# One contraction loop for three row chunks of a unit of input weights

## The diff under test

The three chunks of a unit no longer run one after the other. All three banks are taken first; then for each contraction tile the high weight tile meets the three chunks' high parts and their low parts, and the low weight tile the three high parts, so that successive matmuls write three banks in turn. The three banks come full behind the last contraction tile. In the last gate unit the four `gate_rows` stand behind all chunks; the first gate unit waits for all chunks' rows before it begins.

```diff
-            def columns(phase, l, u, ch, n):
-                b = pe_takes(pe, l, phase, n)
-                sl = slice(ch * CH, (ch + 1) * CH)
+            def columns(phase, l, u):
+                banks = [pe_takes(pe, l, phase, 3 * u + ch) for ch in range(NCH)]
                 for k in range(KF):
-                    ins = three_pass(PS[:, b, 0:CH], ws[:, u % 2, 0, k, :], ws[:, u % 2, 1, k, :], XH[:, k, sl],
-                                     XL[:, k, sl], k == 0, k == KF - 1)
-                ins.then_inc(bank_full[b], 1)
+                    wh, wl = ws[:, u % 2, 0, k, :], ws[:, u % 2, 1, k, :]
+                    for x in (XH, XL):
+                        for ch in range(NCH):
+                            mm(PS[:, banks[ch], 0:CH], wh, x[:, k, ch * CH:(ch + 1) * CH],
+                               start=(k == 0 and x is XH), stop=False)
+                    for ch in range(NCH):
+                        ins = mm(PS[:, banks[ch], 0:CH], wl, XH[:, k, ch * CH:(ch + 1) * CH], start=False,
+                                 stop=(k == KF - 1))
+                        if k == KF - 1:
+                            ins.then_inc(bank_full[banks[ch]], 1)
             for u in range(10):
                 pe.wait_ge(S("split_low"), split_k[("feat", l, u)] + 1)
-                for ch in range(NCH):
-                    columns("feat", l, u, ch, 3 * u + ch)
+                columns("feat", l, u)
...
-                    for ch in range(NCH):
-                        if u == 0:
-                            if ch == 0:
-                                pe.wait_ge(S("xn_back"), 64 * (l + 1))
+                    if u == 0:
+                        pe.wait_ge(S("xn_back"), 64 * (l + 1))
+                        for ch in range(NCH):
                             pe.wait_ge(S(f"xn_back{ch}"), 16 * (l + 1))
-                        columns("gate", l, u, ch, 3 * u + ch)
-                        if u == 3 * KF - 1:
-                            gate_rows(ch)
+                    columns("gate", l, u)
                     if u == 3 * KF - 1:
-                        gate_rows(3)
+                        for n in range(4):
+                            gate_rows(n)
```

## The computation

```python
xn = _rmsnorm(h, w['norm_g']) * (1.0 + scale) + shift
a_in, a_z, b_in, b_z, q_lat, kv_lat, k_rope, c_z, g_all = _split_cols(xn @ w['w_in'])
ya = (_fourier_mix(a_in) * silu(a_z)) @ w['w_br_a']
yb = (_pool_mix(b_in, ...) * silu(b_z)) @ w['w_br_b']
...
yc = (o * silu(c_z)) @ w['w_br_c']          # o: attention
g = sigmoid(g_all).reshape(B, L, 3, D)
y = g[:, :, 0] * ya + g[:, :, 1] * yb + g[:, :, 2] * yc
h_new = h + gate * (y @ w['w_out'])
```

## Baseline

| | |
|---|---|
| Median of three runs | 2453.55 us (2453.13 to 2454.72) |
| Span of the profiled execution | 2451.3 us |
| PE busy | 2321.9 us (95%), 14077 matmuls |
| PE weight loads busy | 2071.9 us (85%) |
| DVE / ACT / POOL busy | 1049.2 / 820.6 / 587.3 us |
| Matmuls of the units (high by high, high by low, low by high) | 1632 of each, mean 345, 335 and 335 ns |
| Waits of TensorE for the diagonals | 20.7 us in 5 waits, the longest 5.6 us |

### One profiled run, no edit

The page is one execution under the profiler, slowest core; times in us unless marked ns, Lnnn a source line. Parts: engine busy times, 40 slices in busy tenths (PEclk is TensorE's granted clock), DMA queues, the critical chain, the costliest instruction groups (busy, mean ns, idle before and its releaser), DMA issues.

```text
span 2451.3 us, 36854 instructions
## 1 busy us (share of the span) xinstructions
PE 2321.9 (95%) x14077; PEld 2071.9 (85%) x14077; DVE 1049.2 (43%) x2757; ACT 820.6 (33%) x2059; POOL 587.3 (24%) x479
## 2 busy tenths in 40 slices
PE   6899989999989999997999998999998999999898
PEld 5899858888888888885989995888888888888798
DVE  3320367777734454546141106777775010101413
ACT  2411346666721111112052212666665111111211
POOL 1211121211122222224432113111211222322433
PEclk8999999999999999998999999999999999999899
DMA  9611100000223233231454102000005111111031
GB/s 281 220 27 27 58 1 1 2 1 1 105 95 85 69 78 86 69 86 54 128 198 135 33 4 57 1 1 1 1 1 189 35 35 35 35 35 52 18 121 78
DMA packets 194334, 155.80 MB, mean 64 GB/s; under 512 B 6556, under 2 KB 185840, under 8 KB 193136
## 3 DMA queue, kind: packets, MB, share of 16 engines
q1 hardware_dynamic: 194160, 153.45, 20.5%
HBM read 124.95 MB, written 28.48 MB: 63 GB/s over the span
## 4 chain that ended last, share of the span: by engine, by line
PE 75%; DVE 7%; issue 2%; ACT 2%; POOL 1%; DMA 0%; DVEq 0%; POOLq 0%; SPq 0%; ACTq 0%
PE ps L1433 18%; PE ps L1435 18%; PE ps L1434 18%; PE ps L1682 10%; PE ps L1595 5%; PE ps L1572 3%; PE ps L1575 1%; DVE kT L1232 1%; DVE partmax L1285 1%; ACT kT L796 1%; DVE xn_low L1358 1%; PE ps L1599 1%; DVE diag L1352 1%; DVE mod_sums L1094 0%; ACT probsT L781 0%
## 5 line engine op out<-in xcount | busy, mean ns | idle before, releaser
L1433 PE MATMUL ps<-xn_high,split_ws 128*128 128x384 f32 x1632 | 562.6, 345 | 8.2 <-POOL split_ws L888 8.2
L1434 PE MATMUL ps<-xn_low,split_ws 128*128 128x384 f32 x1632 | 547.1, 335 | 0.0
L1435 PE MATMUL ps<-xn_high,split_ws 128*128 128x384 f32 x1632 | 547.0, 335 | 0.0
L1433 PEld LDWEIGHTS ps<-xn_high,split_ws 128*128 128x128 f32 x1632 | 307.9, 189 | 15.5 <-POOL split_ws L888 8.5
L1434 PEld LDWEIGHTS ps<-xn_low,split_ws 128*128 128x128 f32 x1632 | 307.9, 189 | 7.1 <-issue 1.0
L1433 PE MATMUL ps<-split_br,xn_high 128*128 128x256 f32 x1008 | 292.6, 290 | 18.7 <-POOL xn_low L895 10.7
L1435 PEld LDWEIGHTS ps<-xn_high,split_ws 128*128 128x128 f32 x1632 | 307.7, 189 | 0.0
L1435 PE MATMUL ps<-split_br,xn_low 128*128 128x256 f32 x1008 | 288.8, 287 | 0.0
L1434 PE MATMUL ps<-split_br,xn_high 128*128 128x256 f32 x1008 | 288.7, 286 | 0.0
L888 POOL TENSOR_TENSOR split_ws<-raw,split_ws 128x1024 fp32r<-128x1024 f32 x68 | 161.9, 2383 | 499.2 <-ACT split_ws L644 498.4
L1298 DVE TENSOR_TENSOR probsT<-ps,probsT 128x384 fp32r<-128x384 f32 x384 | 213.4, 556 | 110.0 <-ACT sum_inv_rows L783 76.1
(11 more groups left out here) (183 smaller groups left out, 3664.2 us busy)
## 6 DMA issues: line engine op xcount, KB each, us to landing
raw<-in_w_in SPq DMA_DIRECT2D x80, 512.0 KB, 4.9
raw<-in_w_mod SPq DMA_DIRECT2D x48, 512.0 KB, 5.3
park_high<-xn_high SPq DMA_DIRECT2D x6, 1536.0 KB, 6.1
park_low<-xn_low SPq DMA_DIRECT2D x6, 1536.0 KB, 10.6
xn_high<-park_high SPq DMA_DIRECT2D x2, 4608.0 KB, 14.5
rows<-in_x_sample SPq DMA_DIRECT2D x16, 512.0 KB, 7.1
raw<-in_w_out SPq DMA_DIRECT2D x16, 512.0 KB, 6.1
rows_mid<-rows SPq DMA_DIRECT2D x9, 512.0 KB, 2.6
```

The source lines that it names most:

```text
L1433: mm(out, wh, xh, start=first, stop=False)
L1434: mm(out, wh, xl, start=False, stop=False)
L1435: return mm(out, wl, xh, start=False, stop=last)
```

## Timing with the edit

Run time stayed within half a per cent, up by 0.43%.

The changed kernel takes 2463.07 us (median of four runs, 2461.65 to 2463.44) against 2453.34 us before in the same measurement. The ratio is 1.0043, 95% interval 1.0029 to 1.0057: about 10 us slower, between 7 and 14 us. The profiled executions span 2461.5 and 2451.3 us, 10.2 us apart.

What follows compares the result with a forecast made beforehand. TensorE was taken to bound the kernel where the change acts, its matmuls gapless in feature and gate units. Terms 8.0 + 2.0 + 1.0 = 11 us slower gave 2464.5 us, between 2455 and 2473, chance 0.78 slower.

Steps and rivals of the forecast that it cites:

- The units themselves keep their time: Inside feature and gate units: matmul pitch stays 0.17 us, so the 72 matmuls of a unit still take about 12.5 us.
- Three banks full at once hide behind the branch matmuls: Behind most units: three sigmoids, about 1.5 us, hide under branch matmuls of 1.8 us or more.
- The last gate unit of layer 1: First chunk ends 46 matmuls later; its chain has no slack, so TensorE's wait grows by 8.0 us.
- Which link holds that chain: Layer 1's last gate unit: sigmoid, weight splits, high parts, low parts, diagonals and gate-row matmuls, no slack, 8.0 us lost.
- Layer 0: Last gate unit: sigmoid 8.0 us later moves the high parts from near 1117.2 to 1119.2, 2.0 us lost.
- The feature units: Behind them ScalarE has two more bank reads after the end, perhaps 0.5 us a layer, 1.0 in the sum.
- The rival: Repeated weights or rotating banks shorten the pitch over 4,896 matmuls: 24 us less, 2440 us; chance 0.12 faster by over 0.2%.

## Afterwards

### Why the prediction came out right, and which terms did not

The main cause is the late first sigmoid in the last gate unit of each layer. With that unit alone changed the kernel took 2462.99 us, with that unit alone put back 2451.01 us, against 2451.59 us before. The forecast was 2464.5 us, and 2463.07 us was measured. The place of the loss and its cause were right; that the sizes agree so well is in part luck, as the third, fourth and last points below show.

- **The units themselves keep their time: right.** The matmuls start 0.173 us apart in both kernels, whether the weight tile repeats or changes and whichever bank is written. Each matmul still has its own weight load, 14,077 of both. The Trainium skill's "TensorE: Matmul & The Clock Gate", section "Step-by-step: what each phase is for", says that the load of the next weights runs while the present matmul streams; the trace agrees, as loads and matmuls are each busy for all of 122.0 us in one stretch of the feature units, with 705 matmuls in both kernels. A repeated tile therefore had no load time to save.
- **Three banks full at once hide behind the branch matmuls: right.** The three sigmoids ran back to back, 1.26 us from 2297.50, under branch matmuls that ran from 2297.64 until the next unit began at 2301.22. That is one of the shortest such stretches: it takes 3.6 us, where the forecast reckoned with 1.8 us or more, so there was twice the room. No wait of TensorE for a sigmoid stands in the trace.
- **The last gate unit of layer 1, forecast 8.0 us for a first sigmoid 46 matmuls later: right in size, it was 8.2 us.** The sigmoid started 12.6 us into the unit instead of 4.7, 8.0 us later. The distance from VectorE's first diagonal in that unit to the last branch matmuls grew from 25.4 to 33.6 us. The path behind the sigmoid was another than the forecast took, though (next point), and that it came out so near is luck: VectorE's first low parts began 19.5 us into the unit instead of 7.9, 11.6 us later, and 3.3 us of that came back, as they took 3.31 us instead of 5.13 and the last diagonals 2.35 us instead of 3.87.
- **Which link holds that chain: only partly right.** The forecast ran it over the sigmoid, the weight splits and the high parts of the merged rows, and did not reckon with the gate-row matmuls' new place. In the changed kernel the high parts are ready by 2319.1 us and VectorE reaches its low parts only at 2320.67 us: the chain there runs over the first gate rows, now behind the unit, and a set of diagonals that takes 5.09 us beside GpSimd, where it took 0.88 us before. Two runs part the links. With the chunks in turn and the gate rows behind them the kernel took 2454.88 us, 3 us more than before; with the one loop and the first gate rows inside it, 2469.05 us. So the late gate rows alone cost little and early ones don't help. The late sigmoid is enough by itself: in the second of these runs the chain did run over the sigmoid and the high parts, the sigmoid was 9.7 us later in layer 1 than before, and the distance grew by 9.5 us. In the changed kernel it also starts the 18 us of GpSimd's work beside which VectorE is slow.
- **Layer 0, forecast 2.0 us: too small, it was 2.8 us.** The high parts start 2.0 us later in the unit, as computed (1120.02 against 1117.18 us, less the 0.83 us by which VectorE's first diagonal began later). But the chain runs over the gate rows here too: the high parts are ready by 1123.0 and VectorE reaches its low parts only at 1124.56, behind a set of diagonals of 5.10 us that the term left out.
- **The feature units, forecast 1.0 us behind them: the size was right, the place wrong.** Behind them ScalarE's two extra reads ran beside the transposes: in layer 0 these began 0.17 us later than before (278.39 against 278.22 us), and some 15 us on it was still 0.17 us. The cost is ahead of them. The first feature unit takes three banks at once and TensorE waits for ScalarE's last reads, 1.0 us in two waits; every kernel with the one loop in the feature units shows it, and neither the kernel before nor the one with only the last gate unit changed does. It is too little for the measured times to tell.
- **A term outside the forecast: how fast TensorE comes back behind its last waits.** In layer 1 before, the granted clock averaged 0.60 in the first 4.8 us of the last branch matmuls, the first 3.4 us of it at 0.50, the lower level of 1.2 GHz; after, it averaged 0.82 in the first 3.5 us and then 1.00. From the start of the branch matmuls to VectorE's first product it was 4.76 us before and 3.46 after in layer 1, 4.76 and 3.95 in layer 0: 2.1 us less in all. That the change gives them back is not shown. With the last gate unit put back, and so with the old order in it, the same stretches took 4.11 and 3.62 us, 1.8 us less than before: one order strays from execution to execution by about as much.

The sum by the two profiled executions: 0.8 us ahead of the last unit of layer 0, 2.8 in it, 0.5 between, 8.2 in the last unit of layer 1, less the 2.1 us of the quicker restarts: 10.2 us, the difference of the two spans. Of the 0.8 and 0.5 us, the waits ahead of the feature units are 1.0 us; the rest is no more than one execution strays from another. At the first of these two places the kernel with only the last unit put back was 0.7 us behind the kernel before and the one with chunks in turn and late gate rows 0.0 us, though both have the one loop up to there. The 2.1 us are no more than that either. Without them and that rest, the two tails and the waits come to 12.0 us, 1 us above the forecast of 11 us, most of it the layer 0 term. The measured difference, 9.7 us with an interval of 7 to 14 us, cannot tell the two apart.

The rival, a pitch shorter by 24 us in all from repeated weights or rotating banks, is ruled out: the pitch stayed at 0.173 us, and the kernel with only the last gate unit of each layer put back, which keeps the one loop in 66 of its 68 units, took 0.9994 of the time before, interval 0.9985 to 1.0003.

### What to carry to other kernels

Sharing a stationary tile between successive matmuls is worth nothing where each of them still loads it and the loads already hide under the streaming; look at the start-to-start distance across a repeated tile in the old trace first. A loop order that finishes several outputs together delays the first of them by the others' work, here by 8 us: ask which consumer starts on the first output, and keep the old order in the one unit where a long tail hangs on it. In a tail of several engines, ask which link starts the others: the early sigmoid gave 8 us back with the gate rows still late, and early gate rows gave nothing back with the sigmoid still late.

### What the runs showed of the hardware beyond this

Four diagonals of 128 x 128 on VectorE take 0.87 us with GpSimd idle and 3.9 to 5.3 us while GpSimd writes splits (4.70 us for 2) or low parts (13.39 us for 12, 1.1 us each). The Trainium skill's "SBUF — State Buffer", section "Who interferes with whom", says that VectorE and GpSimd share a pair of ports that one instruction holds to its end while the other waits, and lists tensor_scalar among those that can take it, where their operands meet its conditions. The trace agrees: 3.88 us for four beside the low parts is 0.97 us for each, near the 1.1 us of one GpSimd instruction. So when GpSimd's stretch falls matters as much as how long it is: with the chunks in turn and the gate rows behind them, GpSimd was done early, and the last two sets of diagonals in layer 1 took 2.35 and 0.87 us instead of 3.91 and 3.87, 4.6 us less.

How fast TensorE came back did not follow from how long it had waited. Before, TensorE waited 2.25 and 5.54 us ahead of the last branch matmuls of layer 1, with one gate-row matmul behind each wait, and these then began with an average granted clock of 0.60 over 4.8 us. In the changed kernel it waited 5.19, 5.57 and 4.02 us, again with one gate-row matmul behind each, and they began with 0.82 over 3.5 us. But the kernel with only the last gate unit changed had nearly the same waits, 5.18, 5.57 and 4.02 us, and began with 0.72 over 3.95 us. So one execution of each does not show which order restarts faster, and what sets the restart stays open here.
